# Low parts of one block on GpSimd, a shorter VectorE chain before the ranks, and idle matmuls of 128 columns

## The chip, the cores and the metric

The kernel runs on one core of one Trainium2 chip. It is one launch with one program, and its time is the device time of that launch in microseconds. The core has five engines with an instruction queue each: TensorE (PE in the rows; its weight loads are PEld), VectorE (DVE), ScalarE (ACT), GpSimd (POOL) and SyncE (SP, which only issues DMAs here). The engines run side by side and wait for each other through semaphores. Before the change, three runs gave 1594.16 to 1594.47 us with a median of 1594.47 us.

## The reference

The reference is a trunk of two layers on 256 tokens of width 2048, all in float32. Each layer has a mixer (attention and gated linear attention in the first, a spatial gating unit in the second) and then a grouped mixture of experts. What matters here is the join of the two:

```python
x = layer_norm(ALPHA * x + mix, ln_mix_g[i], ln_mix_b[i])
ffn = grouped_moe(x, router_w, router_b, moe_w_gate[i], moe_w_up[i], moe_w_down[i])
x = layer_norm(ALPHA * x + ffn, ln_ffn_g[i], ln_ffn_b[i])
```

and inside `grouped_moe`

```python
scores = jax.nn.sigmoid((t @ router_w).astype(jnp.float32))
biased = scores + router_b.astype(jnp.float32)
grp = biased.reshape(-1, N_GROUPS, EXPERTS_PER_GROUP)
grp_score = lax.top_k(grp, GROUP_SCORE_K)[0].sum(-1)
best = jnp.argmax(grp_score, axis=-1)
...
gate = gate / jnp.sum(gate, -1, keepdims=True)
for e in range(N_EXPERTS):
    h = jax.nn.silu(t @ w_gate[e]) * (t @ w_up[e])
    y = y + combine[:, e:e + 1] * (h @ w_down[e])
```

Each token goes to two of 16 experts. The kernel does not multiply every token with every expert: it gives each token a rank (a slot number) within each of its experts, gathers the tokens of an expert into 64 slots, and computes those.

## The kernel before, in words

Tokens lie on the 128 partitions in two halves (`a` = 0, 1, `TT` = 2), and the width of 2048 is cut into four blocks of 512 (`NB`, `NBLK`). A value that must stay exact through a fast matmul is held as a high part and a low part: ScalarE casts `X` into `x_hi` (L2106, semaphore `x_high`, one count per half of a block) and VectorE subtracts, `x_lo = X - x_hi` (`low`, L2543, semaphore `x_low`). In the trace both are parts of the tiles `T_hi` and `T_lo`.

Every engine's program is written out by hand in the order in which it runs. No scheduler moves anything. Between the mixer's output projection and the experts each expert layer has a short serial stretch, `route_tokens`, once on TensorE (from `spread` on) and once on VectorE:

1. VectorE takes the moments of the layer norm, TensorE finishes the router's logits (L1233, L1299), ScalarE takes the sigmoid (L2118).
2. VectorE selects the experts: `ranked` (L2582, L2584, L2586) on the experts within their groups, then on the groups, up to `sel` (L2620, semaphore `sel_ready`). Each step waits for the one before it.
3. Meanwhile ScalarE scales the blocks of `X` (L1778) and casts them (L2106), block 0 first, and TensorE runs idle matmuls on constants, `keep_warm` with 512 columns (L1246) and `keep_warm_half` with 256 (L1251). Their results are never read.
4. When `sel` is there, TensorE adds up the ranks (L1312, L1313, semaphore `rank_done`) and the counts (L1316), and then runs two more `keep_warm_half`. VectorE, right behind `sel`, makes the low parts of block 0 (`low(layer, 0)`, L2623, which runs as L2543), then two small steps to the ranks (L2625, L2628), and then the matrices `place_r` that put tokens into slots (L2661, semaphores `place_half` after the first half and `place_r_ready`).
5. TensorE gathers: `gather` multiplies `x_hi` and `x_lo` with `place_r` (L1339 for the first quarter of block 0, L1348 for the others), VectorE and ScalarE bring the result to `xg` (L2717, L1959), and the experts' products begin (`two_units`, L1392).

After that the experts' weights, 2 MB per DMA, stream through a ring of tiles. SyncE issues a DMA when TensorE has counted `used` for the slot. The low parts of the blocks 1 to 3 are made on VectorE between later steps, and `finished` (L2555) then applies gain and offset to `X` in place.

GpSimd issues a few DMAs and otherwise waits.

Of the kernel before, what the change touches and what calls it, by code (L numbers as in the profile page):

```python
# [24 lines left out]
ALU = mybir.AluOpType  # L25
# [9 lines left out]
TT = SEQ // P  # L35
KT = D // P
NB = 512
# [251 lines left out]
def build(nc, A, out):  # L289
    with ExitStack() as ctx:  # L290
        def sem(name):
            return ctx.enter_context(nc.semaphore(name))
# [49 lines left out]
        def cst(name, n=P):  # L342
            a, b = CONST[name]
            return const[0:n, a:b]
# [137 lines left out]
        qr_rotated, s_shifted, p_ready = (sem(n) for n in ("qr_rotated", "s_shifted", "p_ready"))  # L482
        x_high, x_low = sem("x_high"), sem("x_low")
        logits_done, sigm_done, sel_ready, rank_done, counted, rank_ready, flag_ready = (sem(n) for n in (
# [344 lines left out]
        def _(pool):  # L829
# [8 lines left out]
            def load_mix(layer):  # L838

                pool.dma_start(mix_rows[:, :], A["mix_rows"][layer]).then_inc(mix_in, 16)  # L840

            def first_moe():

                pool.wait_ge(flag_ready, 1)
                many = pool.value_load(flag[0:1, 0:1])
                with pool.If(many > CAP):
                    pool.wait_ge(over_dve[0], len(OVER_DVE) * NEXP * (ROUNDS - 1))
                pool.wait_ge(h_done, NEXP)
# [11 lines left out]
            load_mix(0)  # L860
            pool.wait_ge(ident_in, 16)
            first_moe()
            load_rows(A["od_sgu_ln_g"], A["od_sgu_ln_b"], 1)

# [5 lines left out]
            pool.wait_ge(rows_used, 2)  # L870
            load_mix(1)


        @block.tensor
        def _(pe):
# [371 lines left out]

            def keep_warm_half(n):

                for _ in range(n):  # L1250
                    pe.matmul(bank[2][:, 0:NB // 2], cst("ones"), const[:, 0:NB // 2], start=True, stop=True)  # L1251

# [33 lines left out]
            def route_tokens(layer):  # L1286
# [17 lines left out]
                keep_warm(2)  # L1304
                keep_warm_half(1)

# [10 lines left out]
                ins.then_inc(counted, 1)  # L1317
                keep_warm_half(2)

            def gather(Q, n, qs=range(8), down_rows=None):  # L1320


                for q in qs:
                    if down_rows is None:
                        pe.wait_ge(x_low, 8 * (Q // NQUAD) + 2 * (q // 2) + 2)
                        if q >= 2:
                            pe.wait_ge((xg_out_v, xg_out_a)[q % 2], outs(Q) + q // 2)
# [863 lines left out]
        def _(dve):  # L2191
# [346 lines left out]
            def low(layer, n):  # L2538

                for a in range(TT):  # L2540
                    v = slice(n * NB, (n + 1) * NB)
                    dve.wait_ge(x_high, 8 * layer + 2 * n + a + 1)
                    dve.tensor_tensor(x_lo[:, a, v], X[:, a, v], x_hi[:, a, v], ALU.subtract).then_inc(x_low, 1)  # L2543

            def finished(layer, n):


                for i, op in enumerate((ALU.mult, ALU.add)):
                    dve.wait_ge(mix_spread, 2 * NBLK * layer + 2 * n + i + 1)
                    if i:  # L2550
                        chain.wait()
                        dve.wait_ge(mix_gained, NBLK * layer + n + 1)
                    for a in range(TT):
                        v = X[:, a, n * NB:(n + 1) * NB]
                        ins = dve.tensor_tensor(v, v, bank[mix_bank(2 * n + i)][:], op)  # L2555
                        if i:
                            ins.then_inc(x_ready, 1)
                        elif a:
                            ins.then_inc(mix_gained, 1)
                        else:  # L2560
                            chain(ins)

            def route_tokens(layer):
# [58 lines left out]

                low(layer, 0)  # L2623
                dve.wait_ge(sel_ready, layer + 1)
# [416 lines left out]
```

## Time and profile before

| what | value |
|---|---|
| median of three runs | 1594.47 us |
| the profiled execution | 1593.9 us, of which the trace's span is 1592.0 us |
| busy share: PE, PEld, DVE, ACT, POOL | 97%, 56%, 44%, 27%, 1% |
| granted TensorE clock, mean | 0.995 |
| bytes moved, mean rate | 527.47 MB, 331 GB/s |
| stretch between output projection and first expert product, layer 1 | about 368 to 380 us |
| the same, layer 2 | about 1116 to 1128 us |

The share of busy time says little about this stretch, which is under 2% of the span. It is read from the timeline of the engines, row by row: where one engine's row begins right after another engine's row ends, the second waited for the first. The chain of waits then tells which of these rows the end of the program hangs on. A row with x2 stands for two instructions that follow each other, with the time from the first one's start to the last one's end. An fp32 matmul shows as two records. The ends of matmuls are modelled.

### The profile page before, as it was taken

The numbers are of one execution on the slowest core, as the hardware profiler recorded it, in microseconds if no ns is written. First come the engines' busy times: TensorE is split into PE (matmuls) and PEld (weight loads), VectorE is DVE, ScalarE is ACT, GpSimd is POOL, SyncE is SP. The second block draws the span as 40 slices with busy tenths as digits, with TensorE's granted clock in tenths as the row PEclk, the third lists the DMA queues.
The fourth block names the chain that finished last, engine by engine and source line by source line (L and its number), as shares of the span: only waits on it lengthen the run. The fifth ranks groups of instructions, "written<-read, shape, count | busy, mean of one in ns | idle before, by whom it ended". The sixth has DMA issues, their size and how long they took to land.

```text
span 1592.0 us, 18451 instructions
## 1 busy us (share of the span) xinstructions
PE 1536.3 (97%) x7642; PEld 898.9 (56%) x7642; DVE 701.9 (44%) x1007; ACT 437.1 (27%) x576; POOL 9.5 (1%) x19
## 2 busy tenths in 40 slices
PE   8999999999999999889889999999999999999994
PEld 7888787885344343343338888888534335334332
DVE  5544567645323232332347474463544233233326
ACT  5334466534111111011025443342411002111101
POOL 0010000000000000000000000000000000000000
PEclk9999999999999999999999999999999999999998
DMA  8665243569999999999998555457999999999996
GB/s 321 254 202 211 96 143 122 224 256 370 396 428 427 428 427 427 427 428 428 424 413 325 186 199 184 155 203 291 370 399 428 428 428 427 427 427 428 429 421 247
DMA packets 50886, 527.47 MB, mean 331 GB/s; under 512 B 5579, under 2 KB 5643, under 8 KB 12530
## 3 DMA queue, kind: packets, MB, share of 16 engines
q1 hardware_dynamic: 49586, 522.27, 80.6%
q0 software_dynamic: 1216, 4.02, 0.8%
q8 instruction: 60, 0.98, 0.2%
q14 instruction: 24, 0.20, 0.0%
HBM read 524.17 MB, written 2.10 MB: 331 GB/s over the span
## 4 chain that ended last, share of the span: by engine, by line
PE 84%; DMA 12%; DVE 2%; ACT 1%; SPq 1%; issue 0%; DVEq 0%
PE bank L1392 32%; PE bank L878 10%; PE bank L880 10%; PE bank L879 10%; DMA w_all<-in_moe_w_down 7%; PE bank L1348 3%; PE bank L1460 3%; DMA w_all<-in_moe_w_gate_up 2%; DMA router_pair<-in_moe_w_down 2%; PE bank L1475 1%; PE bank L1550 1%; PE bank L1443 1%; DMA w_land<-in_ev_w_in 1%; PE bank L1361 1%; PE bank L890 1%; PE bank L1114 0%
## 5 line engine op out<-in xcount | busy, mean ns | idle before, releaser
L1392 PE MATMUL bank<-w_all,xg 128*64 128x512 f32 x1856 | 414.7, 596 | 13.1 <-DMA w_all<-in_moe_w_gate_up 12.3
L878 PE MATMUL bank<-w_hi,T_hi 128*128 128x512 f32 x736 | 290.4, 395 | 3.3 <-DVE w_lo L2280 1.7
L880 PE MATMUL bank<-w_hi,T_lo 128*128 128x512 f32 x736 | 286.8, 390 | 0.0
L879 PE MATMUL bank<-w_lo,T_hi 128*128 128x512 f32 x736 | 286.5, 389 | 0.0
L2200 DVE TENSOR_TENSOR w_lo<-w_land,w_hi 128x2048 fp32r<-128x2048 f32 x90 | 205.1, 2290 | 178.9 <-ACT w_hi L1754 178.7
L1392 PEld LDWEIGHTS bank<-w_all,xg 128*64 128x64 f32 x1856 | 127.7, 137 | 267.3 <-issue 241.0
L1754 ACT CAST w_hi<-w_land 128x2048 fp32r<-128x2048 f32 x94 | 178.4, 1912 | 223.5 <-PE bank L880 221.3
L2769 DVE TENSOR_TENSOR y_lo<-bank,y_hi 128x512 fp32r<-128x512 f32 x54 | 37.4, 692 | 411.8 <-ACT y_hi L2009 411.8
L2780 DVE SCALAR_TENSOR_TENSOR X<-bank,weight,X 128x512 f32<-128x512 f32 x224 | 152.5, 744 | 49.6 <-PE bank L1460 49.6
L878 PEld LDWEIGHTS bank<-w_hi,T_hi 128*128 128x128 f32 x736 | 138.2, 188 | 35.8 <-issue 4.6
L880 PEld LDWEIGHTS bank<-w_hi,T_lo 128*128 128x128 f32 x736 | 138.1, 188 | 29.1
L879 PEld LDWEIGHTS bank<-w_lo,T_hi 128*128 128x128 f32 x736 | 138.3, 188 | 27.7
L1986 ACT COPY gu_s<-bank 128x512 f32<-128x512 f32 x32 | 18.8, 586 | 454.1 <-PE bank L1392 454.1
L1392 PE MATMUL bank<-w_all,hT_even 128*64 128x512 f32 x416 | 94.6, 596 | 5.5 <-DMA w_all<-in_moe_w_down 5.5
L1392 PE MATMUL bank<-w_all,hT_odd 128*64 128x512 f32 x352 | 80.1, 596 | 1.7 <-DMA w_all<-in_moe_w_down 1.7
L2009 ACT CAST y_hi<-bank 128x512 fp32r<-128x512 f32 x54 | 31.7, 587 | 173.4 <-PE bank L1392 173.4
L1392 PEld LDWEIGHTS bank<-w_all,hT_even 128*64 128x64 f32 x416 | 29.5, 137 | 57.8 <-issue 57.1
L2717 DVE TENSOR_SCALAR xg<-bank,gb 128x256 f32<-128x256 f32 x64 | 32.2, 540 | 46.9 <-PE bank L1348 39.8
L1460 PE MATMUL bank<-y_hi,placeT 64*128 64x512 f32 (+1 forms) x224 | 51.3, 444 | 0.0
L1392 PEld LDWEIGHTS bank<-w_all,hT_odd 128*64 128x64 f32 x352 | 24.7, 137 | 44.7 <-issue 43.9
L1959 ACT ACTIVATE xg<-bank,gb 128x256 f32<-128x256 f32 x64 | 33.1, 562 | 58.2 <-PE bank L1348 53.6
L1460 PEld LDWEIGHTS bank<-y_hi,placeT 64*128 64x128 f32 (+1 forms) x224 | 21.6, 184 | 43.7 <-issue 40.5
(381 smaller groups left out, 1421.0 us busy)
## 6 DMA issues: line engine op xcount, KB each, us to landing
w_all<-in_moe_w_gate_up SPq DMA_DIRECT2D x114, 2048.0 KB, 19.3
w_all<-in_moe_w_down SPq DMA_DIRECT2D x50, 2048.0 KB, 20.5
w_land<-in_od_w_in SPq DMA_DIRECT2D x32, 1024.0 KB, 4.8
w_land<-in_ev_w_in SPq DMA_DIRECT2D x31, 1024.0 KB, 4.9
router_pair<-in_moe_w_gate_up SPq DMA_DIRECT2D x10, 2048.0 KB, 15.6
w_land<-in_ev_w_out SPq DMA_DIRECT2D x16, 1024.0 KB, 4.9
w_land<-in_od_w_out SPq DMA_DIRECT2D x16, 1024.0 KB, 4.8
router_pair<-in_moe_w_down SPq DMA_DIRECT2D x6, 2048.0 KB, 21.0
```

The lines of the kernel that those rows point to most:

```text
L878: pe.matmul(dst, hi_l, hi_r, start=start, stop=False)
L879: pe.matmul(dst, hi_l, lo_r, start=False, stop=False)
L880: return pe.matmul(dst, lo_l, hi_r, start=False, stop=stop)
L1348: ins = pe.matmul(dst, (x_hi, x_lo)[k][:, a, t * P:(t + 1) * P], place_r[:, a, 0:n, 0, :], start=k == 0 and a == 0, stop=k == 1 and a == T ...
L1392: ins = pe.matmul(dst[halves[h], :], cols(c), U.weights(q, pos + h)[:, c, :], start=start and c == 0, stop=stop and c == 3)
L1460: ins = pe.matmul(bank[4 + 2 * a + h][:], placeT[rows_h, e % 2, a * P:(a + 1) * P], (y_hi, y_lo)[k][rows_h, at_h, :], start=k == 0, stop=k ...
L1754: act.copy(w_hi[:, j, 0:4 * n], w_land[:, 4 * h + j, 0:4 * n]).then_inc(hi_done, 1)
L1959: return act.activation(dst, src, ACT.Identity, bias=gb[:, t, 1:2], scale=gb[:, t, 0:1])
L2200: dve.tensor_tensor(w_lo[:, 4 * h + j, w], w_land[:, 4 * h + j, w], w_hi[:, j, w], ALU.subtract) \
L2717: return dve.tensor_scalar(dst, src, gb[:, t, 0:1], gb[:, t, 1:2], ALU.mult, ALU.add)
L2769: dve.tensor_tensor(y_lo[:, p, :], bank[2 + p][:], y_hi[:, p, :], ALU.subtract) \
L2780: dve.scalar_tensor_tensor(v, bank[4 + 2 * a + h][:], weight[:, e % 4, a:a + 1], v, ALU.mult, ALU.add).then_inc(acc_done, 1)
```

## The change

GpSimd gets `low_first`: two subtractions per expert layer that make `x_lo` of block 0, one per half of the tokens. Each waits for its `x_high` count and signals a new semaphore, `x_low_first`. VectorE no longer makes that block: after `sel` it goes on to the two steps of the ranks. Two readers follow the new semaphore: the gather of the first two quarters on TensorE, and on VectorE the first instruction of `finished` for block 0, which overwrites `X`. The counts of `x_low` are renumbered from eight to six per layer. On TensorE the idle matmuls ahead of the ranks (one of 256 columns) and behind the counts (two of 256 columns) become one of 128 columns each.

```diff
--- before.py
+++ after.py
@@ -480,7 +480,7 @@
         z_soft, logg_ready, kdec_ready, go_silu, ob_sq, ob_rec, ob_root = (sem(n) for n in (
             "z_soft", "logg_ready", "kdec_ready", "go_silu", "ob_sq", "ob_rec", "ob_root"))
         qr_rotated, s_shifted, p_ready = (sem(n) for n in ("qr_rotated", "s_shifted", "p_ready"))
-        x_high, x_low = sem("x_high"), sem("x_low")
+        x_high, x_low, x_low_first = sem("x_high"), sem("x_low"), sem("x_low_first")
         logits_done, sigm_done, sel_ready, rank_done, counted, rank_ready, flag_ready = (sem(n) for n in (
             "logits_done", "sigm_done", "sel_ready", "rank_done", "counted", "rank_ready", "flag_ready"))
         rw_summed, counts_taken = sem("rw_summed"), sem("counts_taken")
@@ -839,6 +839,13 @@
 
                 pool.dma_start(mix_rows[:, :], A["mix_rows"][layer]).then_inc(mix_in, 16)
 
+            def low_first(layer):
+
+                for a in range(TT):
+                    pool.wait_ge(x_high, 8 * layer + a + 1)
+                    pool.tensor_tensor(x_lo[:, a, 0:NB], X[:, a, 0:NB], x_hi[:, a, 0:NB], ALU.subtract) \
+                        .then_inc(x_low_first, 1)
+
             def first_moe():
 
                 pool.wait_ge(flag_ready, 1)
@@ -859,6 +866,7 @@
             pool.wait_ge(att_filled, FILL_AT[("v", 3)] + 1)
             load_mix(0)
             pool.wait_ge(ident_in, 16)
+            low_first(0)
             first_moe()
             load_rows(A["od_sgu_ln_g"], A["od_sgu_ln_b"], 1)
 
@@ -869,6 +877,7 @@
             pool.dma_start(bsT[:], A["od_b_s"]).then_inc(ws_in, 16)
             pool.wait_ge(rows_used, 2)
             load_mix(1)
+            low_first(1)
 
 
         @block.tensor
@@ -1245,10 +1254,9 @@
                 for _ in range(n):
                     pe.matmul(bank[2][:], cst("ones"), const[:, 0:NB], start=True, stop=True)
 
-            def keep_warm_half(n):
-
-                for _ in range(n):
-                    pe.matmul(bank[2][:, 0:NB // 2], cst("ones"), const[:, 0:NB // 2], start=True, stop=True)
+            def keep_warm_part(n):
+
+                pe.matmul(bank[2][:, 0:n], cst("ones"), const[:, 0:n], start=True, stop=True)
 
             def out_projection(layer, sb0, ev0, t0, src, ready, after_first=lambda: None):
                 first_block(sb0, t0, src, ready, after_first)
@@ -1302,7 +1310,7 @@
                 keep_warm(1)
                 spread(layer, (2, 3))
                 keep_warm(2)
-                keep_warm_half(1)
+                keep_warm_part(NB // 4)
 
                 pe.wait_ge(sel_ready, layer + 1)
                 sel = route[:, 15]
@@ -1315,14 +1323,18 @@
                 for a in range(TT):
                     ins = pe.matmul(bank[3][:, 0:NEXP], cst("ones"), sel[:, a, :], start=a == 0, stop=a == 1)
                 ins.then_inc(counted, 1)
-                keep_warm_half(2)
+                keep_warm_part(NB // 4)
 
             def gather(Q, n, qs=range(8), down_rows=None):
 
 
                 for q in qs:
                     if down_rows is None:
-                        pe.wait_ge(x_low, 8 * (Q // NQUAD) + 2 * (q // 2) + 2)
+                        layer = Q // NQUAD
+                        if q < 2:
+                            pe.wait_ge(x_low_first, 2 * layer + 2)
+                        else:
+                            pe.wait_ge(x_low, 6 * layer + 2 * (q // 2))
                         if q >= 2:
                             pe.wait_ge((xg_out_v, xg_out_a)[q % 2], outs(Q) + q // 2)
                     if q in (1, 2) and down_rows is not None:
@@ -2547,6 +2559,8 @@
 
                 for i, op in enumerate((ALU.mult, ALU.add)):
                     dve.wait_ge(mix_spread, 2 * NBLK * layer + 2 * n + i + 1)
+                    if n == i == 0:
+                        dve.wait_ge(x_low_first, 2 * layer + 2)
                     if i:
                         chain.wait()
                         dve.wait_ge(mix_gained, NBLK * layer + n + 1)
@@ -2620,7 +2634,6 @@
                 dve.tensor_tensor(sel.rearrange("p a (g e) -> p (a g) e", e=EPG), first_two,
                                   order.unsqueeze(2).to_broadcast([P, TT * NGRP, EPG]), ALU.mult).then_inc(sel_ready, 1)
 
-                low(layer, 0)
                 dve.wait_ge(sel_ready, layer + 1)
                 step(dve.tensor_scalar(r13, sel, -FAR, FAR, ALU.mult, ALU.add))
                 dve.wait_ge(rank_done, layer + 1)
```

The order of instructions moves at three places. The first is GpSimd's queue, from its DMA of `mix_rows` for the first expert layer to the read of the overflow flag. Before:

```order
L840 DMA mix_rows<-in_mix_rows 40x512
L845 TENSOR_LOAD flag
L846 COMPARE_AND_BRANCH
L846 UNCONDITIONAL_BRANCH
L835 DMA rows<-in_od_sgu_ln_g 128x4x512
```

And now, where `T_lo<-X,T_hi` are the two subtractions:

```order
L840 DMA mix_rows<-in_mix_rows 40x512
L846 ISA
L846 TENSOR_TENSOR T_lo<-X,T_hi 128x512 x2
L852 TENSOR_LOAD flag
L853 COMPARE_AND_BRANCH
L853 UNCONDITIONAL_BRANCH
L835 DMA rows<-in_od_sgu_ln_g 128x4x512
```

Two subtractions have come in ahead of the flag. In the second expert layer two more stand at the end of the queue.

The second is VectorE in the first expert layer, from the last steps of the selection to the first result of the gather. Before:

```order
L2582 TENSOR_TENSOR route<-route 128x32
L2584 TENSOR_TENSOR route<-route,const 128x32
L2586 TENSOR_REDUCE route<-route 128x8
L2619 TENSOR_SCALAR route<-route 128x8
L2620 TENSOR_TENSOR route<-route 128x32
L2543 TENSOR_TENSOR T_lo<-X,T_hi 128x512 x2
L2625 TENSOR_SCALAR route<-route 128x32
L2628 TENSOR_TENSOR rank<-bank,route 128x32
L2661 TENSOR_TENSOR place_r<-const,rank 128x4x64 x2
```

And now:

```order
L2596 TENSOR_TENSOR route<-route 128x32
L2598 TENSOR_TENSOR route<-route,const 128x32
L2600 TENSOR_REDUCE route<-route 128x8
L2633 TENSOR_SCALAR route<-route 128x8
L2634 TENSOR_TENSOR route<-route 128x32
L2638 TENSOR_SCALAR route<-route 128x32
L2641 TENSOR_TENSOR rank<-bank,route 128x32
L2674 TENSOR_TENSOR place_r<-const,rank 128x4x64 x2
```

The two subtractions between `sel` and the ranks are gone; all else stands in the same order.

The third is TensorE at the same place, from the idle matmul ahead of the ranks to the first matmul of the gather. Before:

```order
L1251 MATMUL bank<-const 128x256
L1313 MATMUL bank<-route,const 128x16
L1312 MATMUL bank<-route,const 128x16
L1313 MATMUL bank<-route,const 128x16
L1316 MATMUL bank<-route,const 128x16 x2
L1251 MATMUL bank<-const 128x256 x2
L1339 MATMUL bank<-place_r,T_hi 128x256
```

And now:

```order
L1259 MATMUL bank<-const 128x128
L1321 MATMUL bank<-route,const 128x16
L1320 MATMUL bank<-route,const 128x16
L1321 MATMUL bank<-route,const 128x16
L1324 MATMUL bank<-route,const 128x16 x2
L1259 MATMUL bank<-const 128x128
L1351 MATMUL bank<-place_r,T_hi 128x256
```

Only the three idle matmuls have changed, in number and width.

## Rows read from the trace of the kernel before

**Rows 1.** The page, part 4: shares of the chain that ended last, by engine.
```profile
PE 84%; DMA 12%; DVE 2%; ACT 1%; SPq 1%; issue 0%; DVEq 0%
```

**Rows 2.** Busy time by stretch: us, PE, PEld, DVE, ACT, POOL, PEclk, DMA share, GB/s.
```profile
384.00:388.00 4.00, 4.00 (x28) 2.44 (x28) 3.11 (x6) 2.87 (x6) 0.00 (x0) 1.00 0.89 328
...
410.00:420.00 10.00, 10.00 (x46) 3.48 (x44) 5.64 (x10) 1.83 (x4) 0.00 (x0) 1.00 0.84 333
...
420.00:440.00 20.00, 20.00 (x102) 7.36 (x100) 7.30 (x13) 1.81 (x4) 0.00 (x0) 1.00 1.00 410
...
1157.00:1167.00 10.00, 10.00 (x46) 3.48 (x44) 5.15 (x9) 1.83 (x4) 0.00 (x0) 1.00 0.90 349
```

**Rows 3.** Timeline, SyncE queue: start us, us, engine, line, operation, what ended its wait.
```profile
416.47 0.33 SPq L731 DMA_DIRECT2D w_all<-in_moe_w_down  x1
...
420.71 14.12 SPq L731 DMA_DIRECT2D w_all<-in_moe_w_gate_up  x4
```

**Rows 4.** Timeline, VectorE, first expert layer: selection, low parts, ranks, places.
```profile
371.91 0.38 DVE L2608 SCALAR_TENSOR_TENSOR route<-bank,small,route 128x16 f32<-128x16 f32 x2 [0.49 <-PE bank L1299]
...
374.75 0.19 DVE L2584 TENSOR_TENSOR route<-route,const 128x32 f32<-128x32 f32 x1
...
375.41 0.19 DVE L2620 TENSOR_TENSOR route<-route 128x32 f32<-128x32 f32 x1
...
375.52 1.28 DVE L2543 TENSOR_TENSOR T_lo<-X,T_hi 128x512 fp32r<-128x512 f32 x2
...
376.93 0.19 DVE L2628 TENSOR_TENSOR rank<-bank,route 128x32 f32<-128x32 f32 x1
...
377.15 0.76 DVE L2661 TENSOR_TENSOR place_r<-const,rank 128x256 fp32r<-128x256 f32 x2
```

**Rows 5.** Timeline, ScalarE, first expert layer: the casts that release the low parts.
```profile
373.93 1.12 ACT L2106 CAST T_hi<-X 128x512 fp32r<-128x512 f32 x2
```

**Rows 6.** Timeline, TensorE, first expert layer: router fold, ranks, idle matmuls, first gather.
```profile
371.18 0.62 PE L1299 MATMUL bank<-const,logitsT 128*128 128x16 f32 x4
...
375.65 0.40 PE L1313 MATMUL bank<-route,const 128*128 128x16 f32 x2
...
376.12 0.37 PE L1313 MATMUL bank<-route,const 128*128 128x16 f32 x2
...
376.79 1.11 PE L1251 MATMUL bank<-const 128*128 128x256 f32 x4
...
377.63 0.38 PE L1339 MATMUL bank<-place_r,T_hi 128*128 128x256 f32 x1
```

**Rows 7.** The chain in order of time, TensorE idle matmuls: start us, us, what.
```profile
375.32 0.43 PE bank L1251 x2
...
376.94 0.96 PE bank L1251 x4
```

**Rows 8.** Groups by line and shape, VectorE: busy, mean ns, idle before.
```profile
L2200 DVE TENSOR_TENSOR w_lo<-w_land,w_hi 128x2048 fp32r<-128x2048 f32 x90 | 205.1, 2290 | 178.9 <-ACT w_hi L1754 178.7 <-DVE UV L2253 0.2
...
L2543 DVE TENSOR_TENSOR T_lo<-X,T_hi 128x512 fp32r<-128x512 f32 x16 | 10.1, 684 | 0.0
```

**Rows 9.** Timeline, VectorE beside a GpSimd DMA issue.
```profile
945.98 4.50 DVE L2200 TENSOR_TENSOR w_lo<-w_land,w_hi 128x2048 fp32r<-128x2048 f32 x2 [0.16 <-DVE UV L2253]
```

**Rows 10.** Timeline, GpSimd: the DMA issue beside it.
```profile
946.17 0.53 POOL L840 DMA_DIRECT2D mix_rows<-in_mix_rows  x1 [89.83 <-DVEq L2263]
```

**Rows 11.** Timeline, second expert layer: the same VectorE selection row.
```profile
1123.22 0.19 DVE L2620 TENSOR_TENSOR route<-route 128x32 f32<-128x32 f32 x1
```

**Rows 12.** Timeline, VectorE, first expert layer: the first update of X.
```profile
381.11 1.28 DVE L2555 TENSOR_TENSOR X<-X,bank 128x512 f32<-128x512 f32 x2
```

**Rows 13.** Timeline, the last TensorE row of the program.
```profile
1574.98 0.28 PE L1513 MATMUL bank<-y_lo,placeT 128*128 128x256 f32 x1
```

**Rows 14.** Busy time and granted clock after it.
```profile
1577.00:1578.00 1.00, 0.00 (x0) 0.00 (x0) 0.90 (x6) 0.01 (x1) 0.00 (x0) 1.00 0.03 8
...
1579.00:1580.00 1.00, 0.00 (x0) 0.00 (x0) 1.00 (x3) 0.00 (x0) 0.00 (x0) 0.50 0.00 0
```

## The prediction, made before the changed kernel had run

> **What bounds the kernel now.** I read the chain of waits first, by engine: 84% of it is TensorE and 12% DMA [rows 1]. So an edit on VectorE or GpSimd counts only where TensorE waits for it, and the reader should look for the places where TensorE's next row begins right behind another engine's.
>
> The second view is busy time by stretch, for what follows the edited code. From 384 to 388 us and from 410 to 420 us TensorE is busy without a pause while the DMA share is only 0.89 and 0.84; from 420 us on the DMA share is 1.00 [rows 2]. In the first 40 us of the experts the DMAs therefore wait for TensorE, which frees ring slots, and not the other way round. The timeline of SyncE shows it: it issues one transfer at 416.47 and the next four from 420.71 us, each upon a slot freed by TensorE [rows 3]. From there on the transfers are the limit, so the end of the expert layer lies a fixed time behind those issues. Whatever shifts TensorE's first gather shifts them, and so the end, by the same amount. The second expert layer has the same dip (0.90 from 1157 to 1167 us) [rows 2], and its selection ends 747.81 us after the first layer's (1123.22 less 375.41) [rows 4, 11]. So I count every effect once per layer, twice in all, at full value.
>
> The third view is the timeline around the first gather. The selection's last VectorE row runs from 375.41 to 375.60, the two low parts of block 0 to 376.80, the ranks start at 376.93 and the place matrices at 377.15 [rows 4]. On TensorE the first rank matmuls start at 375.65, the second pair ends at 376.49 (376.12 and 0.37), four records of idle matmuls start at 376.79, and the gather starts at 377.63 [rows 6]. The chain puts the end of those idle matmuls at 377.90 (376.94 and 0.96) [rows 7]. So two things finish together here: the place matrices and the idle matmuls.
>
> **The change part by part.**
>
> *VectorE without the low parts.* 1.28 us of work go, but not 1.28 us of path. The ranks need TensorE's rank matmuls too. Those end at 376.49, and VectorE starts about 0.11 us behind such an end (router fold: 371.18 and 0.62 is 371.80, VectorE at 371.91) [rows 4, 6]. So the ranks could start at 376.60 in place of 376.93, 0.33 us earlier. Place matrices follow 0.22 us later (376.93 to 377.15) and the gather 0.48 us after that (377.15 to 377.63) [rows 4, 6]: 377.30 in place of 377.63. Late next are TensorE's own rank matmuls.
>
> *Idle matmuls.* The ones behind the counts take 0.96 us of the chain for four records of 256 columns [rows 7]; two records of 128 are a quarter, 0.24, and end near 377.18, before 377.30. Left at their width they would hold the gather to where it is, so this edit is what lets the first one show. The ones ahead of the ranks (0.43 us [rows 7]) end beside the selection: the rank matmuls start 0.05 us behind its end [rows 4, 6]. I count that half at nothing; by the chain it could give up to 0.10 us (375.75 less 375.65).
>
> *GpSimd's two subtractions.* They can start when the first cast is done: two casts in 1.12 us from 373.93, so half of it, 374.49, and the second at 375.05 [rows 5]; with the wait's end I take 374.6. No row has GpSimd do arithmetic on a tile. From below, the same subtraction takes VectorE 0.64 us (1.28 for two) [rows 4]; from above I take VectorE's subtraction of four times the length, 2.29 us [rows 8]. The ends are far apart and the shape is that of the lower one, so I take the middle of their ratio, the root of 0.64 times 2.29, 1.2 us each. Both are then done at 374.6 and 2.4, 377.0, ahead of 377.30. At 2.29 they end at 379.2 and TensorE waits for them. The Trainium skill, "GPSIMD Engine Reference", section "Performance versus the Vector engine", gives 4497 against 2293 ns for such an operation on 2048 elements; the trace's 2290 ns [rows 8] agrees with the second. From that page I estimate 1.96 times VectorE's mean of 684 ns [rows 8], 1.34 us, and with that in the sum below it would come out 0.3 us later.
>
> *What they cost beside VectorE.* This is the term that sets the sign. From 374.6 on, VectorE still has two selection instructions that read two tiles each, at 374.75 and 375.41 [rows 4], and each step waits for the one before. No row shows GpSimd reading tiles beside VectorE. From below: no delay, as when GpSimd issued a DMA in 0.53 us inside a stretch of two VectorE subtractions that took 4.50, twice their usual 2.29 less the overlap [rows 8, 9, 10]. From above: VectorE stands still for both subtractions in full, 2.4 us. That nearest row is no good guide, since a DMA issue reads no tile and these subtractions read two. I take one subtraction in the way, 1.2 us, half of the upper end. A selection that ends 1.2 us later moves the ranks' start by the same, and 0.33 of it is given back by the first edit: 0.87 us per layer.
>
> *New waits.* Behind the gather's wait on TensorE stand the rest of the gather and all expert products; it is covered as long as the subtractions end by 377.30, and in the forecast they end at about 377.2 (1.2 twice and a VectorE step of 0.19 between them), well ahead of a gather that has moved to 378.50. Behind VectorE's new wait stands the first update of X at 381.11 [rows 12], 3.9 us later than that. On GpSimd the flag's read and later DMAs stand behind; they are needed hundreds of us later. ScalarE and SyncE change nothing.
>
> *Sum.* Two layers at 0.87 are 1.7 us. Against the profiled execution (span 1592.0, in all 1593.9) that is 1595.6; this execution lies 0.6 below the median of the runs shown, so against the median of 1594.47 it is 1596.2. With the bounds of one subtraction in place of 1.2, 0.64 gives 0.31 per layer and 1595.1, 2.29 gives 1.96 and 1598.4.
>
> **The rivals.**
>
> *The two engines do not disturb each other.* Then the gather starts 0.33 us earlier in each layer, 0.7 in all, 1593.8. For it: the DMA issue beside a subtraction [rows 9, 10]. Against it: that issue reads no tile, and 1.2 us each leaves just 0.3 us before TensorE would wait for the low parts. If GpSimd is slow as well (2.29 each), the gather starts at 379.2, 1.6 later, and the time is 1597.7.
>
> *VectorE waits for both subtractions, and the kernel is slower.* The second is released at 375.05, long before the first ends, so it can follow without a gap; or VectorE gets one instruction in between and is held again at the next. The selection ends up to 2.4 us later, the gather 2.07 later, two layers 4.1: 1598.6. It is slower by over 0.2% from 1.6 us per layer on, which is a subtraction of 0.97 us or more in this pattern. For it: the two steps with two operands at 374.75 and 375.41 [rows 4] lie one on each side of the first subtraction's likely end, and the selection is serial. Against it: no row. The Trainium skill, "SBUF — State Buffer", section "Who interferes with whom", says that a VectorE instruction with two SBUF inputs and a GpSimd instruction that reads SBUF share a port, and that the one which starts second waits for the whole of the other. No run so far shows it; by that rule one or both subtractions stand in the way, and the undisturbed case is out.
>
> *TensorE's clock falls.* With shorter idle matmuls and a late selection TensorE would stand for about 1.3 us ahead of the ranks (375.5 to 376.8). At the program's end the clock was still at full rate (1.00, 2.4 GHz) in the stretch to 1578, 2.7 us after the last matmul's end at 1575.26, and at half (0.50, 1.2 GHz) from 1579 [rows 13, 14]. So one such pause should not lower it. If it fell, each microsecond of matmul work behind it would cost another; three of these per layer on top of the forecast are 6 us, past 1602.
>
> **How the numbers follow.** One subtraction in the way: 0.42. Undisturbed: 0.25. Both in the way: 0.22. Undisturbed but GpSimd late: 0.06. Clock: 0.05. A difference under 0.2%, 3.2 us, is what a measurement of this kernel can't tell from no change: 1591.3 to 1597.7. The forecast's own range is 1595.1 to 1598.4. The range for all cases goes from 1593.5 to 1599.2, which holds the undisturbed case and nearly all of the slow one, and leaves out the clock. Slower by over 0.2%: three quarters of the slow rival (0.17), a tenth of the forecast (0.04) and the clock's and late cases (0.05), 0.25 rounded down for their overlap with 1597.7. Faster by over 0.2% would need 1.6 us per layer, more than the VectorE work that is removed: 0.02. The rest, 0.73, is no change.
>
> **What would show it.** Right: GpSimd's two subtractions start near 374.6 in the first layer, one of VectorE's selection steps has a gap of about one of them ahead of it or lasts longer by that, and TensorE's gather starts near 378.5. Undisturbed: the selection ends at 375.60 and the gather starts at 377.3. Both in the way: the selection ends at 377.5 or later. The clock column of 372 to 384 us should stay at 1.00, and the issues at 416.47 and 420.71 should move by as much as the gather; if they don't, the step on which the sum over the layers rests is wrong.

## The result, and the profile after

The changed kernel takes 1598.96 us (median of 6 runs, 1597.56 to 1600.76); the kernel before, run beside it, 1594.32 us (6 runs, 1592.13 to 1594.95). The ratio is 1.0031 with a 95% interval from 1.002 to 1.0041: 0.3% slower, 4.6 us. The profiled execution took 1597.56 us with a span of 1595.8 and a mean granted clock of 0.991; before these were 1593.9, 1592.0 and 0.995.

The page, part 4, the chain by engine. [rows 1] had TensorE at 84% and DMA at 12%:

```profile
PE 83%; DMA 13%; DVE 2%; SPq 1%; ACT 1%; issue 0%; DVEq 0%; ACTq 0%
```

The shares have hardly moved: the change sits in a stretch of 8 us per expert layer. The timeline of that stretch in the first layer, from the first row of the selection's second ranking on (start us, us, engine, line, operation, and in brackets the idle time and what ended it). First ScalarE, GpSimd and VectorE, against [rows 4, 5]:

```profile
372.16 1.12 ACT L2118 CAST T_hi<-X 128x512 fp32r<-128x512 f32 x2
...
372.74 0.21 DVE L2596 TENSOR_TENSOR route<-route 128x32 f32<-128x32 f32 x1
372.91 2.49 POOL L846 TENSOR_TENSOR T_lo<-X,T_hi 128x512 fp32r<-128x512 f32 x2 [112.99 <-ACT T_hi L2118]
...
372.98 1.25 DVE L2598 TENSOR_TENSOR route<-route,const 128x32 f32<-128x32 f32 x1
...
374.26 0.19 DVE L2600 TENSOR_REDUCE route<-route 128x8 f32<-128x32 f32 x1
374.48 0.96 DVE L2633 TENSOR_SCALAR route<-route 128x8 f32<-128x8 f32 x1
...
375.47 0.19 DVE L2634 TENSOR_TENSOR route<-route 128x32 f32<-128x32 f32 x1
...
376.67 0.19 DVE L2641 TENSOR_TENSOR rank<-bank,route 128x32 f32<-128x32 f32 x1 [0.79 <-PE bank L1321]
...
376.90 0.76 DVE L2674 TENSOR_TENSOR place_r<-const,rank 128x256 fp32r<-128x256 f32 x2
```

The two subtractions on GpSimd start at 372.91, 0.17 us behind the ranking's first row, and run back to back until 375.40. VectorE shows no gap in that time; instead two of its small steps are long. L2598, with two operands, takes 1.25 us in place of 0.19, as long as the first subtraction. L2600, a reduction of one operand, takes its usual 0.19 although the second subtraction is under way. L2633, a scalar step on one operand of 8 elements, takes 0.96 in place of 0.18 and ends at 375.44, with the second subtraction. So both subtractions are waited for, 1.06 and 0.78 us, 1.84 in all.

TensorE in the same stretch, against [rows 6]:

```profile
373.40 0.38 PE L1259 MATMUL bank<-const 128*128 128x128 f32 x2
...
375.72 0.40 PE L1321 MATMUL bank<-route,const 128*128 128x16 f32 x2 [1.94 <-DVE route L2634]
...
376.86 0.66 PE L1259 MATMUL bank<-const 128*128 128x128 f32 x2
...
377.38 0.58 PE L1351 MATMUL bank<-place_r,T_hi 128*128 128x256 f32 x1
...
377.75 0.42 PE L1351 MATMUL bank<-place_r,T_lo 128*128 128x256 f32 x1
...
377.97 0.42 PE L1351 MATMUL bank<-place_r,T_hi 128*128 128x256 f32 x1
...
380.81 3.65 PE L1404 MATMUL bank<-w_all,xg 128*64 128x512 f32 x16
```

It stands for 1.94 us ahead of the rank matmuls. The gather's matmuls then follow each other 0.22 us apart (377.75 to 377.97), nearly twice the 0.12 that the experiment below shows at full clock. The busy time by stretch says why (us, PE, PEld, DVE, ACT, POOL, PEclk, DMA share, GB/s), here for both layers:

```profile
374.00:376.00 2.00, 0.28 (x3) 0.28 (x3) 1.74 (x5) 1.73 (x3) 1.40 (x2) 1.00 0.97 418
376.00:378.00 2.00, 2.00 (x15) 1.85 (x15) 1.04 (x4) 0.00 (x0) 0.00 (x0) 0.75 0.98 418
378.00:380.00 2.00, 2.00 (x11) 2.00 (x11) 0.51 (x2) 0.00 (x0) 0.00 (x0) 0.50 1.03 442
380.00:382.00 2.00, 2.00 (x12) 1.16 (x13) 2.00 (x5) 1.08 (x3) 0.00 (x0) 0.90 1.01 434
1126.00:1128.00 2.00, 1.93 (x14) 1.71 (x14) 1.18 (x5) 0.10 (x1) 0.00 (x0) 0.98 0.96 410
1128.00:1130.00 2.00, 2.00 (x11) 1.99 (x10) 0.34 (x2) 0.00 (x0) 0.00 (x0) 0.50 0.98 418
1130.00:1132.00 2.00, 2.00 (x11) 1.41 (x12) 2.00 (x5) 0.59 (x2) 0.00 (x0) 0.67 1.03 442
```

The kernel before had its gather in these two stretches:

```profile
376.00:378.00 2.00, 2.00 (x16) 1.78 (x15) 1.93 (x7) 1.50 (x3) 0.00 (x0) 1.00 0.96 410
378.00:380.00 2.00, 1.91 (x16) 1.70 (x14) 1.01 (x3) 0.06 (x1) 0.00 (x0) 1.00 1.07 459
```

In the changed kernel the clock is at 1.00 (2.4 GHz) during the pause and falls only behind it: 0.75 from 376 to 378 us is half of that stretch at 0.50, which is 1.2 GHz, and 378 to 380 us is at 0.50 throughout. In between TensorE had stood for 1.94 us and then run the rank matmuls of 16 columns. The second layer does the same.

SyncE's first two issues of the experts, against 416.47 and 420.71 in [rows 3]:

```profile
417.21 0.33 SPq L731 DMA_DIRECT2D w_all<-in_moe_w_down  x1
421.45 0.33 SPq L731 DMA_DIRECT2D w_all<-in_moe_w_gate_up  x1
```

Both are 0.74 us later, although this execution came to the selection 1.76 us earlier (372.74 against 374.50): 2.50 us late relative to it. The first expert product, 8.07 us behind that row in place of 5.54, is 2.53 late. What is lost ahead of the experts is thus lost at the issues as well.

### The profile page after: what moved, and what is told of

It is laid out like the page before. It is cut to its first block, busy times and chain, and to the rows that moved or that the text cites. A ratio compares the mean times of both kernels' runs of the same rounds, so it can differ in the third digit from the quotient of the medians.

```text
span 1595.8 us, 18447 instructions
## 1 busy us (share of the span) xinstructions
PE 1539.2 (96%) x7638; PEld 901.7 (57%) x7638; DVE 703.2 (44%) x1003; ACT 436.6 (27%) x576; POOL 14.5 (1%) x23
## 4 chain that ended last, share of the span: by engine, by line
PE 83%; DMA 13%; DVE 2%; SPq 1%; ACT 1%; issue 0%; DVEq 0%; ACTq 0%
PE bank L1404 32%; PE bank L887 11%; PE bank L889 11%; PE bank L888 11%; DMA w_all<-in_moe_w_down 7%; DMA w_all<-in_moe_w_gate_up 4%; PE bank L1360 3%; PE bank L1472 3%; DMA rows<-in_ln_ffn_b 1%; PE bank L1562 1%; PE bank L1455 1%; PE bank L1373 1%; PE bank L1487 1%; PE bank L899 1%; PE bank L1123 1%; SPq L778 1%
```

## The experiments

Two causes were to be told apart and sized: GpSimd's subtractions hold VectorE, and TensorE's pause lowers its clock. Against them stood that one of the two makes up the whole loss, and that the narrow idle matmuls do it by themselves. The table gives, in us from the start of the ranking's first row in each kernel's own timeline (374.50 us before, 372.74 after, in the first layer), where the stretch's steps lie, first and second layer. "Late" is the first expert product of both layers against before, summed; "time" is the difference of the medians.

| kernel | selection ends | gather starts | first product | late | time |
|---|---|---|---|---|---|
| before | 1.10; 1.09 | 3.13; 3.13 | 5.54; 5.55 | | |
| after | 2.92; 2.85 | 4.64; 4.57 | 8.07; 8.19 | 5.17 | +4.64 |
| e1_fill | 2.93; 2.86 | 4.64; 4.57 | 7.05; 6.99 | 2.95 | +2.94 |
| e2_old_idle | 2.92; 2.85 | 6.33; 4.81 | 10.23; 8.39 | 7.53 | +6.68 |
| e3_no_low | 1.10; 1.09 | 2.81; 2.80 | 5.22; 5.21 | -0.66 | -0.35 |
| e4_memset | 1.37; 1.37 | 3.08; 3.08 | 5.49; 5.49 | -0.11 | +0.66 |
| e5_one_half | 2.14; 2.07 | 3.86; 3.78 | 6.27; 6.19 | 1.37 | +1.93 |
| e6_short_idle | 1.10; 1.09 | 3.13; 3.13 | 6.59; 6.14 | 1.64 | -0.20 |
| e7_pause | 1.09; 1.10 | 3.73; 3.13 | 7.41; 6.84 | 3.16 | +2.28 |

The positions come from one execution, the times from many. Executions of one kernel lie 2.6 to 4.7 us apart, and the intervals of the ratios below reach 1.4 us or more to either side, so the last two columns can be held against each other to between 1 and 2 us only; what is known of e6_short_idle is told there.

**The pause filled.** Two idle matmuls of 512 columns more, in place of the one of 128, ahead of the ranks; the rest as after.

```diff
-                keep_warm(2)
-                keep_warm_part(NB // 4)
+                keep_warm(4)
```

> The changed kernel, with four idle matmuls of 512 columns ahead of the ranks in place of two and one of 128, so that TensorE stands still for about 0.2 us there and not 1.9. Theory: the loss has two parts, VectorE held by both GpSimd subtractions (1.5 us per layer at the gather's start) and the clock's fall behind the pause (1.0 to 1.2 us per layer). Then the clock stays at 1.00 from 372 to 384 us, the gather still starts 4.6 us after VectorE's L2596, the first product 7.0 to 7.1 us after it in place of 8.1, and the time is about 1596.7. Rival, the fall has another cause than the pause, or costs nothing behind the first product: the clock falls as before, or the first product moves and the time stays near 1599.

Measured: 1596.55 us (11 runs, 1594.39 to 1597.45) against 1593.61 for before (27 runs), ratio 1.0017, interval 1.0008 to 1.0026. The timeline, VectorE and TensorE, and the stretches that after had at 0.75 and 0.50:

```profile
372.82 1.25 DVE L2597 TENSOR_TENSOR route<-route,const 128x32 f32<-128x32 f32 x1
...
374.32 0.96 DVE L2632 TENSOR_SCALAR route<-route 128x8 f32<-128x8 f32 x1
...
375.56 0.40 PE L1320 MATMUL bank<-route,const 128*128 128x16 f32 x2 [0.45 <-DVE route L2633]
...
377.21 0.39 PE L1350 MATMUL bank<-place_r,T_hi 128*128 128x256 f32 x1
...
377.77 0.28 PE L1350 MATMUL bank<-place_r,T_lo 128*128 128x256 f32 x1
...
377.89 0.28 PE L1350 MATMUL bank<-place_r,T_hi 128*128 128x256 f32 x1
```

```profile
376.00:378.00 2.00, 1.95 (x15) 1.72 (x15) 1.04 (x4) 0.00 (x0) 0.00 (x0) 1.00 1.00 426
378.00:380.00 2.00, 1.87 (x15) 1.48 (x15) 1.43 (x3) 0.48 (x2) 0.00 (x0) 1.00 0.99 426
```

VectorE is held exactly as in after, but TensorE stands for 0.45 us only, its clock stays at 1.00 in both layers and the gather's matmuls are 0.12 us apart. What is left, 1.51 and 1.44 us of gather start, is the hold by itself: 2.95 us, and the medians differ by 2.94. So close an agreement is chance, as the interval reaches from 1.3 to 4.1 us. The clock's part of after is the rest: 5.17 less 2.95, 2.22 us, which is 1.02 in the first layer and 1.20 in the second. By the medians it is 1.70 us; all six runs of after lie above all eleven of e1_fill, though by just 0.1 us at the nearest (1597.56 and 1597.45).

**The idle matmuls at their old width**, first the one ahead of the ranks, then the two behind the counts; the rest as after.

```diff
-                keep_warm_part(NB // 4)
+                keep_warm_part(NB // 2)
...
-                keep_warm_part(NB // 4)
+                keep_warm_part(NB // 2)
+                keep_warm_part(NB // 2)
```

> The changed kernel with the idle matmuls of the kernel before: 256 columns ahead of the ranks, twice 256 behind the counts. TensorE's pause ahead of the ranks is about 1.8 us in place of 1.9. Theory, the pause lowers the clock: the clock falls still, the wider matmuls behind the counts take the gather's start 0.6 us or more later, and the time is 1599 to 1602. Rival, the narrower idle matmuls lowered it: the clock stays at 1.00, the gather starts 0.6 us later than in the changed kernel but the first product 0.5 us earlier, and the time is about 1598.

Measured: 1600.29 us (5 runs, 1597.23 to 1601.85), ratio 1.0036, interval 1.0022 to 1.0049. The pause is still 1.73 us, the clock still falls in both layers, and in the first it is at 0.85 from 376 us, ahead of the idle matmuls, so that these four records of 256 columns take 2.05 us and hold the gather to 6.33:

```profile
378.86 2.05 PE L1259 MATMUL bank<-const 128*128 128x256 f32 x4
```

```profile
376.00:378.00 2.00, 0.99 (x6) 0.99 (x7) 1.11 (x3) 1.02 (x2) 0.70 (x1) 0.85 1.07 459
```

So the changed kernel's clock falls without the narrow matmuls too. In this execution the wide ones behind the pause made the loss larger, 7.53 us against 5.17; the times don't tell the two kernels apart, as their intervals overlap.

**No low parts for block 0.** GpSimd is left alone, and TensorE's gather takes the high parts of block 0 twice.

```diff
-            low_first(0)
...
-                            pe.wait_ge(x_low_first, 2 * layer + 2)
+                            pe.wait_ge(x_high, 8 * layer + 2)
...
-  (x_hi, x_lo)[k][:, a, t * P:(t + 1) * P]
+  (x_hi, x_hi if q < 2 else x_lo)[k][:, a, t * P:(t + 1) * P]
```

> The changed kernel in which no engine makes the low part of block 0 (the gather of that block reads the high part twice): the bound of what taking it off VectorE can give. Theory: without GpSimd beside it the selection takes the 1.1 us of the kernel before, the gather starts 0.33 us earlier than there (2.8 us after VectorE's L2596), the clock stays at 1.00 with the idle matmuls of 128 columns, and the time is 0.7 us below the kernel before, 1593.6. Rival, the short idle matmuls alone lower the clock: it falls, and the time is 1595 or more.

Measured: 1593.26 us (11 runs, 1591.45 to 1595.42), ratio 0.9999, interval 0.999 to 1.0008. The gather starts 0.32 and 0.33 us earlier and the clock stays at 1.00. This is the most that taking the low parts off VectorE can give here, 0.66 us, and a measurement of the time doesn't tell it from nothing.

**GpSimd writes and doesn't read.** A memset of the same size at the same place:

```diff
-                    pool.tensor_tensor(x_lo[:, a, 0:NB], X[:, a, 0:NB], x_hi[:, a, 0:NB], ALU.subtract) \
+                    pool.memset(x_lo[:, a, 0:NB].bitcast(F32), 0.0) \
```

> The changed kernel in which GpSimd fills the low parts of block 0 with zeros in place of subtracting: the same waits and places, it writes tiles and reads none. Theory, the two engines take turns over reading: VectorE's L2598 with two operands takes its 0.19 us, and only the one-operand step L2633 could wait, if it is held by writes too; the gather starts within 0.8 us of the case without low parts. Rival, VectorE is held by any GpSimd instruction: L2598 lasts as long as the first fill, above 0.5 us, and L2633 as long as the second.

Measured: 1594.27 us (11 runs, 1592.07 to 1595.76), ratio 1.0002, interval 0.9993 to 1.0011. The timeline, GpSimd and VectorE, with the same four steps of the selection as after:

```profile
374.22 0.99 POOL L846 MEMSET T_lo<- 128x512 f32 x2 [112.97 <-ACT T_hi L2118]
...
374.33 0.19 DVE L2598 TENSOR_TENSOR route<-route,const 128x32 f32<-128x32 f32 x1
...
374.55 0.19 DVE L2600 TENSOR_REDUCE route<-route 128x8 f32<-128x32 f32 x1
...
374.78 0.47 DVE L2633 TENSOR_SCALAR route<-route 128x8 f32<-128x8 f32 x1
```

The two-operand step runs at its 0.19 us under the first memset, so what held it in after was GpSimd's reading. The scalar step on one operand is held all the same, 0.29 us, until the second memset has ended at 375.21. So GpSimd's reads hold the one step, and its writes are enough for the other.

**One subtraction on GpSimd, one on VectorE**, behind the selection:

```diff
-                for a in range(TT):
+                for a in range(1):
...
+                dve.wait_ge(x_high, 8 * layer + 2)
+                dve.tensor_tensor(x_lo[:, 1, 0:NB], X[:, 1, 0:NB], x_hi[:, 1, 0:NB], ALU.subtract).then_inc(x_low_first, 1)
                 dve.wait_ge(sel_ready, layer + 1)
```

> The changed kernel in which GpSimd makes the low part of one half of the tokens only and VectorE that of the other, behind the selection as before. Theory, each GpSimd subtraction holds VectorE once for nearly its length: L2598 lasts about 1.2 us, L2633 its 0.18, the selection ends about 1.05 us late in place of 1.83, the gather starts 3.9 us behind VectorE's L2596 (0.75 later than in the kernel before, 0.75 earlier than in the changed one). With the clock at 1.00 that is 1595.1 (1593.6 and twice 0.75); if a pause of TensorE of 1.1 us is enough to lower it, 1597. Rival, the hold comes from GpSimd starting up and not from each subtraction: the selection ends as late as with two.

Measured: 1596.08 us (11 runs, 1594.1 to 1597.61) against 1594.15 for before (27 runs), ratio 1.0013, interval 1.0004 to 1.0022. The timeline, GpSimd, VectorE, TensorE:

```profile
374.73 1.26 POOL L846 TENSOR_TENSOR T_lo<-X,T_hi 128x512 fp32r<-128x512 f32 x1 [113.03 <-ACT T_hi L2118]
...
374.80 1.24 DVE L2598 TENSOR_TENSOR route<-route,const 128x32 f32<-128x32 f32 x1
...
376.29 0.18 DVE L2633 TENSOR_SCALAR route<-route 128x8 f32<-128x8 f32 x1
...
376.75 0.39 PE L1321 MATMUL bank<-route,const 128*128 128x16 f32 x2 [1.16 <-DVE route L2634]
```

Only L2598 is held; with no second subtraction L2633 is back at 0.18. The first product is late by 0.73 and 0.64 us. This is the case that the forecast took for the change itself, at 0.87 per layer. TensorE stands for 1.16 us and its clock stays at 1.00 in both layers of this execution; here the stretch behind the pause in the first:

```profile
376.00:378.00 2.00, 1.25 (x11) 1.25 (x12) 1.55 (x8) 1.54 (x3) 0.00 (x0) 1.00 1.07 459
```

The medians differ by 1.93 us where 1.37 are late, more than the 1.5 that was expected with the clock at 1.00; whether the clock fell in some of the other executions isn't shown.

**The narrow idle matmuls on the kernel before**, both places, nothing else:

```diff
-                keep_warm_half(1)
+                keep_warm_part(NB // 4)
...
-                keep_warm_half(2)
+                keep_warm_part(NB // 4)
```

> The kernel before with only the idle matmuls changed to one of 128 columns at each of the two places. Theory: the clock stays at 1.00, since TensorE's pauses are 0.1 and 0.5 us, the gather waits for the place matrices and starts at most 0.1 us earlier, 1593.4 to 1593.6. Rival, the short idle matmuls lower the clock: it falls in one or both layers, and the time is 1594.6 or more.

Measured: 1593.95 us (11 runs, 1593.36 to 1595.96), ratio 1.0001, interval 0.9992 to 1.001. The gather starts where it did, since the low parts on VectorE still set it. But in the profiled execution, with 1595.96 us the slowest of the eleven, the clock fell in both layers. The kernel was run once more, e9_short_again below, and there it didn't. The gather's first row and the stretch that holds most of the rest of it, first in e6_short_idle, then in e9_short_again:

```profile
375.42 0.38 PE L1338 MATMUL bank<-place_r,T_hi 128*128 128x256 f32 x1 [0.38 <-DVE place_r L2660]
```

```profile
376.00:378.00 2.00, 2.00 (x11) 2.00 (x11) 0.72 (x2) 0.00 (x0) 0.00 (x0) 0.50 1.04 442
```

```profile
377.38 0.39 PE L1338 MATMUL bank<-place_r,T_hi 128*128 128x256 f32 x1 [0.38 <-DVE place_r L2660]
```

```profile
378.00:380.00 2.00, 1.87 (x16) 1.65 (x17) 1.26 (x3) 0.31 (x1) 0.00 (x0) 1.00 1.05 451
```

The two executions have the same instructions, and the same 0.38 us of idle time ahead of the gather; one is at half the clock behind it, the other at full. So with these short idle matmuls the clock can fall in the kernel before too, and the pause alone doesn't tell in which execution. The expectation, 1.00 throughout, held in one execution of two. Where it fell, the first products come 1.64 us late over the two layers, and that execution is 1.81 us above the median of before. Of the eleven times four are 1595.29 us or more and seven 1593.95 or less, which would fit a fall in four of them; just one of them has a trace, and before has times up to 1596.25 as well.

**A pause without GpSimd.** As the last kernel, and no idle matmuls ahead of the ranks:

```diff
-                keep_warm(2)
-                keep_warm_part(NB // 4)
```

> As the kernel before with only the idle matmuls changed, and the two idle matmuls of 512 columns and the one of 128 ahead of the ranks left out as well, so that TensorE stands still for about 2.2 us while VectorE ends the selection; GpSimd does nothing there. Theory, the pause by itself lowers the clock: it falls to 0.50 within the gather, the gather starts where it did, the first product 1.0 to 1.2 us later in each layer, 1595.6 to 1596.0. Rival, GpSimd's work is part of the fall: the clock stays at 1.00 and the time is that of the kernel before, 1593.6.

Measured: 1596.43 us (11 runs, 1594.88 to 1598.79), ratio 1.0019, interval 1.001 to 1.0028. The timeline, TensorE, and the stretches, three of the first layer behind the one with the pause and one of the second:

```profile
373.83 0.61 PE L1310 MATMUL bank<-route,const 128*128 128x16 f32 x2 [2.25 <-DVE route L2617]
```

```profile
372.00:374.00 2.00, 0.17 (x1) 0.17 (x2) 1.75 (x9) 2.00 (x5) 0.00 (x0) 0.80 0.94 393
374.00:376.00 2.00, 2.00 (x11) 2.00 (x11) 1.63 (x6) 1.67 (x3) 0.00 (x0) 0.50 1.01 434
376.00:378.00 2.00, 2.00 (x10) 2.00 (x11) 0.47 (x3) 0.00 (x0) 0.00 (x0) 0.50 1.05 451
378.00:380.00 2.00, 2.00 (x11) 1.88 (x9) 1.49 (x3) 0.00 (x0) 0.00 (x0) 0.50 0.99 426
1126.00:1128.00 2.00, 2.00 (x11) 2.00 (x11) 0.57 (x2) 0.00 (x0) 0.00 (x0) 0.50 1.02 434
```

The pause is 2.25 us, VectorE isn't disturbed, the selection ends at 1.09 as before, and the clock falls in both layers; the first products come 1.87 and 1.29 us late, more than the 1.0 to 1.2 expected. In the first layer the clock is down inside the pause already (0.80 from 372 to 374 us, and TensorE starts again at 373.83), so the rank matmuls run at half clock too and the gather starts 0.60 us late. So the clock falls behind a long pause without any work of GpSimd, and this costs time without any hold: 2.28 us by the medians, where the same narrow idle matmuls without the pause (e6_short_idle) show no loss.

**Three kernels once more**, one run each: before, e6_short_idle and after, all unchanged.

> The kernel before, once more, for a second profile. Theory, the clock's fall behind a short pause is a matter of the single execution: here it may fall in either layer or in none, and where it falls the first product comes 0.6 to 1.2 us later than the 5.54 us behind VectorE's L2582 that the first profile shows. Rival, the wider idle matmuls of this kernel rule it out: 1.00 in both layers.

> The kernel before with the short idle matmuls, once more. In its first profile the clock fell in both layers behind pauses of 0.1 and 0.4 us, while its median is that of the kernel before. Theory, a matter of the single execution: at least one layer here has no fall. Rival, the short idle matmuls always lower it: both layers fall again.

> The changed kernel, once more. Theory, a pause of 1.9 us ahead of the ranks lowers the clock in nearly every execution: it falls in both layers again, the first product starts 8.1 us behind VectorE's L2596, and L2598 and L2633 last 1.2 and 0.96 us again. Rival, the fall was chance: at least one layer stays at 1.00.

Measured: 1592.18, 1593.90 and 1598.88 us, with 1594.17 for before beside them. The clock stays at 1.00 in both layers of the first two, and falls in both layers of after. Before has thus two profiled executions without a fall, too few to say that its wider idle matmuls rule one out. In after it falls earlier in the first layer than the first time, ahead of the idle matmuls behind the counts: the first products come 3.36 and 2.34 us late, of which 1.85 and 0.90 are behind the hold's 1.51 and 1.44. In after the clock's part thus lies between 0.9 and 1.9 us per layer over the two executions.

## Why the prediction missed

The forecast was no change, 1596.2 us; the kernel is slower by 0.3%, 1598.96 us, a time inside the range for all cases, outside the forecast's own range of 1595.1 to 1598.4, and nearest to the rival in which VectorE waits for both subtractions (1598.6). That the rival's sum is so near is luck: it holds 4.1 us of VectorE's wait and no clock, and the traces show 2.95 us of the one and 2.22 of the other. Step by step:

*VectorE without the low parts*, 0.33 us earlier once nothing holds VectorE: 0.32 and 0.33 in e3_no_low. Right, and late next were TensorE's rank matmuls, as said.

*The duration on GpSimd*, estimated at 1.2 us between 0.64 and 2.29. The groups by line and shape (busy, mean ns of one, idle before), GpSimd and VectorE for the same operation:

```profile
L846 POOL TENSOR_TENSOR T_lo<-X,T_hi 128x512 fp32r<-128x512 f32 x4 | 5.0, 1260 | 288.7 <-ACT T_hi L2118 288.7
...
L2555 DVE TENSOR_TENSOR T_lo<-X,T_hi 128x512 fp32r<-128x512 f32 x12 | 7.5, 683 | 0.0
```

It is 1.26 us, 1.84 times VectorE's 0.68: the term was sized right. The Trainium skill, "GPSIMD Engine Reference", section "Performance versus the Vector engine", led to an estimate of 1.34; the trace's 1.26 lies about midway between that and the forecast's 1.2. The low parts were never late: they end at 375.40, 1.98 us ahead of the gather.

*"One subtraction in the way"* is the first step that failed. Both are. The forecast took half of its upper end, with no row for it, and counted only VectorE's two steps that read two tiles. The first of them waited for the first subtraction, as it says. The second subtraction was met by the scalar step with one operand, which lies between the two and wasn't counted. By the forecast's own times the other two-tile step was in danger too: delayed by 1.2 us, it starts at 376.6, while the second subtraction runs to about 377.2. Whether it would have waited isn't shown, since the scalar step had already let that subtraction pass. The term was put at 1.2 us of hold and 0.87 of gather per layer; it is 1.84 (1.06 and 0.78) and, with 0.33 given back, 1.51. e5_one_half, where one subtraction really is in the way, shows 0.73 and 0.64. It is less than the rival's 2.07 since the usual time of the three steps L2598, L2600 and L2633, 0.6 us, runs under the subtractions. The Trainium skill, "SBUF — State Buffer", section "Who interferes with whom", names two cases, and the trace agrees with both: an instruction with two SBUF inputs waits for a GpSimd instruction that reads (1.25 us beside a subtraction, 0.19 beside a memset), and a scalar step whose operands allow it can take the shared pair by itself, where a reduction doesn't (0.96 and 0.47 for L2633, 0.19 for L2600). The prediction drew on the first of these only.

*"One such pause should not lower it"* is the second. It was argued from the program's end, where the clock still stood at 1.00 2.7 us behind the last matmul [rows 13, 14], and from a pause of about 1.3 us. The pause is 1.94 us, mainly as the hold was undersized, and the clock fell in both layers of after, in two executions of two. That row was no proof either: in after the clock too stands at 1.00 while TensorE pauses, and falls behind it, when the narrow rank matmuls are already through. The cost was put at some 3 us per layer if it came; it is 0.9 to 1.9. When a fall comes stays open: in e7_pause's first layer it lies inside the pause, in after behind it. So does what decides with shorter pauses: e5_one_half kept the clock with 1.16 us, and e6_short_idle lost it in one execution of two with 0.38.

*The idle matmuls* behind the counts were out of the gather's way at 128 columns, as forecast: they end at 377.52 by the rows' modelled ends, but the gather starts 0.48 us behind the place matrices (376.90 to 377.38), as before. The half ahead of the ranks was counted at nothing. These idle matmuls are TensorE's cover: in before they end at 375.75, behind the selection [rows 7], 1.25 us behind the ranking's first row, and in after 1.04 us behind it (373.78 less 372.74). So narrowing them took 0.21 us of cover; the rest of the pause is the longer selection. At the old width it is 1.73 us and the clock falls all the same (e2_old_idle), and e1_fill shows that a cover 0.45 us short of the wait saves the clock in that execution.

*From the gather to the end*: the issues moved by 2.50 us where the first product moved by 2.53, and over two layers 2.95 us of lateness cost 2.94 us of time in e1_fill. From the ranking's first row in the first layer to that in the second, after takes 750.37 us and before 747.82, 2.55 more, though such a distance varies (e3_no_low, with nothing late, has 749.24). Right, as far as 1 to 2 us of variation can show it.

So of the 5.17 us by which the first products come late in after's first trace, 2.95 are the hold and 2.22 the clock. No kernel here is faster than before by more than its measurement tells, and taking these low parts off VectorE has 0.66 us to give at the most.

## What to carry to other kernels

Before work is moved to GpSimd, look at every small VectorE instruction that will run beside it, the ones with a single operand too: with 0.2 us each they cost nothing alone, and each can wait for most of a GpSimd instruction of over 1 us. When a stretch ahead of TensorE gets longer, lengthen the idle matmuls that cover it by as much in the same edit, and read the granted clock of the stretches behind the pause, not of the pause alone. And before making a serial stretch shorter, leave the work out altogether once: it shows how much there is to win.

## What the runs showed of the hardware

A held VectorE instruction shows as a long one, not as idle time in front of it: 1.25 us for a step of 0.19, with the next one 0.03 us behind it. GpSimd's two subtractions take 2.49 us together beside VectorE's steps and one alone 1.26 (e5_one_half); no run has them without VectorE at work, so whether they lose time as well isn't shown. And a memset on GpSimd, which reads nothing, still holds a one-operand scalar step of VectorE on 128 x 8 elements: 0.47 us in place of 0.18.

The same kernel can run its gather at half or at full clock from one execution to the next (e6_short_idle and e9_short_again). So the clock of such a stretch in one profile isn't a property of the kernel.
